# Product blocks moved between attention steps, and LRU output blocks taken two at a time

## What was changed

The numbers of product blocks per attention step are set anew (64 in all as before, the last two now in step 12). The transposes of the last pair's values, and ScalarE's copy of them, move from step 11 to step 13. ScalarE waits for two of its own copies before it reads them at step 11. In the second mixer the first three output pieces go through the heads by twos instead of six and then two, and VectorE makes the low halves of heads 0 and 1 ahead of the last scan, those of heads 2 and 3 ahead of the products of heads 4 and 5.

```diff
-PAIR_FILL = [6, 5, 5] + [6] * 8 + [0] * 7
+PAIR_FILL = [5, 5, 5, 6] + [5, 5, 6, 7] + [4, 4, 4, 6] + [2] + [0] * 5
...
                 fill_wide(PAIR_FILL[n] // 2)
                 if 1 <= n < ATTN_STEPS + 1:
                     turn(n - 1)
-                if n % 4 == 3 and n < 12:
-                    turn_v(n // 4 + 1)
+                if n in (3, 7, 13):
+                    turn_v({3: 1, 7: 2, 13: 3}[n])
                 fill_wide(PAIR_FILL[n] - PAIR_FILL[n] // 2)
...
-            for a, z in ((0, KT - 2), (KT - 2, KT)):
+            for a, z in ((0, 2), (2, 4), (4, 6), (6, KT)):
                 for p in range(first, first + 3):
                     out_blocks(p, a, z, range(KT), y1_hi, y1_lo)
...
-                if i == 3 and pair < 3:
-                    copy_v(pair + 1)
+                if n in (3, 7, 13):
+                    copy_v({3: 1, 7: 2, 13: 3}[n])
...
                 if n == 11:
+                    act.wait_ge(o_copied, 2)
                     y_high(4, ks[:, 0, :])
                     y_high(5, ks[:, 1, :])
...
             scan(6)
+            low(0)
+            low(1)
             scan(7)
             mixed(2)
             mixed(3)
-            low(0)
-            low(1)
             gate(6)
+            low(2)
+            low(3)
             mixed(4)
             mixed(5)
-            low(2)
-            low(3)
             gate(7)
```

## What the kernel has to compute

```python
def mixer_ab(h, w_in, conv_w, ln_g, ln_b, w_out):          # layer 0
    u_val, u_gate, q, k, v = jnp.split(h @ w_in, ...)
    ya = conformer_conv(u_val, u_gate, conv_w, ln_g, ln_b) # sigmoid gate, 31 taps, layer norm, silu
    yb = moba_attention(q, k, v)                           # 8 heads of 64, causal, alibi slopes
    return jnp.concatenate([ya, yb], axis=-1) @ w_out

def rg_lru(x, w_r, b_r, w_i, b_i, lam):
    r = jax.nn.sigmoid(einsum("bshi,hij->bshj", xb, w_r) + b_r)
    i = jax.nn.sigmoid(einsum("bshi,hij->bshj", xb, w_i) + b_i)
    log_a = -LRU_C * r * jax.nn.softplus(-lam)
    a, bx = jnp.exp(log_a), jnp.sqrt(-jnp.expm1(2.0 * log_a)) * (i * x)
    ...                                                    # h_t = a_t h_{t-1} + bx_t

def mixer_c(h, w_in, conv_w, conv_b, w_r, b_r, w_i, b_i, lam, w_out):   # layer 1
    gate, xr = jnp.split(h @ w_in, 2, axis=-1)
    xr = causal_depthwise_conv(xr, conv_w) + conv_b
    return (rg_lru(xr, ...) * jax.nn.gelu(gate)) @ w_out

def first_block(x, ...):
    for layer in range(2):
        x = x + mixer(rmsnorm(x, ...))                     # mixer_ab, then mixer_c
        x = x + sq_relu_mlp(rmsnorm(x, ...))
    return rmsnorm(x, final_norm)
```

## Where the time went without the edit

| what | us |
|---|---|
| median of 3 runs | 3024.77 (3021.19 to 3025.27) |
| profiled execution, its own time | 3023.52 |
| span of its profile | 3021.4 |
| TensorE matmul, VectorE, ScalarE, GpSimd busy | 2903.2, 1472.0, 997.1, 1370.8 |

### Profiler output for the unedited kernel

One profiled execution on the slowest core, in us unless ns is written; L12 is line 12 of the kernel. 1 busy time (PEld: TensorE's weight loads), 2 busy tenths in 40 slices (PEclk: granted clock), 3 DMA queues, 4 the chain that ended last, 5 costly groups with the idle time before them and its releaser, 6 DMA issues. The chain is left out here.

```text
span 3021.4 us, 46267 instructions
## 1 busy us (share of the span) xinstructions
PE 2903.2 (96%) x18790; PEld 2598.0 (86%) x18790; DVE 1472.0 (49%) x2412; ACT 997.1 (33%) x1476; POOL 1370.8 (45%) x1748
## 2 busy tenths in 40 slices
PE   9999999999999999989879999999998898999999
PEld 6778888877888889877779999999987788999999
DVE  6955222276422248975344444325876434444241
ACT  3453222354322233433333322224333333322221
POOL 5425645556555554422125545456442113554554
PEclk9989999999999999999999999999999999999999
DMA  5103332232233324213314233223322412332222
GB/s 171 63 31 102 98 97 91 78 104 90 91 92 98 98 84 141 71 53 89 94 51 134 85 91 91 91 80 97 99 70 64 107 50 96 113 91 91 91 91 71
DMA packets 124632, 271.25 MB, mean 90 GB/s; under 512 B 22808, under 2 KB 59032, under 8 KB 124184
## 3 DMA queue, kind: packets, MB, share of 16 engines
q1 hardware_dynamic: 73104, 246.05, 25.8%
q10 hardware_dynamic: 51336, 22.41, 2.7%
HBM read 250.35 MB, written 18.07 MB: 89 GB/s over the span
## 5 line engine op out<-in xcount | busy, mean ns | idle before, releaser
L615 POOL TENSOR_TENSOR w_lo<-w_raw,w_hi 128x256 fp32r<-128x256 f32 x1744 | 1370.6, 817 | 1633.5 <-ACT w_hi L1251 1633.0
L642 PE MATMUL acc<-n_hi,w_hi 128*128 128x264 f32 (+1 forms) x3104 | 783.8, 314 | 6.8 <-POOL w_lo L615 3.3
L642 PE MATMUL acc<-n_lo,w_hi 128*128 128x264 f32 (+1 forms) x3104 | 775.0, 312 | 0.0
L642 PE MATMUL acc<-n_hi,w_lo 128*128 128x264 f32 (+1 forms) x3104 | 772.8, 311 | 0.0
L1251 ACT ACTIVATE w_hi<-w_raw 128x1024 fp32r<-128x1024 f32 (+1 forms) x436 | 455.0, 1044 | 721.6 <-PE acc L642 624.9
L642 PEld LDWEIGHTS acc<-n_hi,w_hi 128*128 128x128 f32 x3104 | 508.2, 188 | 58.8 <-issue 17.6
L642 PEld LDWEIGHTS acc<-n_lo,w_hi 128*128 128x128 f32 x3104 | 506.3, 188 | 34.5 <-issue 2.6
L642 PEld LDWEIGHTS acc<-n_hi,w_lo 128*128 128x128 f32 x3104 | 506.4, 189 | 31.3
L2096 DVE TENSOR_TENSOR x<-x,acc 128x512 f32<-128x512 f32 (+1 forms) x144 | 100.0, 695 | 572.5 <-PE acc L642 524.9
L642 PE MATMUL acc<-hidden_lo,w_hi 128*128 128x264 f32 (+1 forms) x1216 | 345.3, 331 | 0.0
L642 PE MATMUL acc<-hidden_hi,w_hi 128*128 128x264 f32 (+1 forms) x1216 | 345.2, 331 | 0.0
(11 more groups left out here) (475 smaller groups left out, 3798.6 us busy)
## 6 DMA issues: line engine op xcount, KB each, us to landing
w_raw<-in_stream SPq DMA_DIRECT2D x420, 512.0 KB, 3.5
unit_blocks<-unit_scratch ACTq DMA_DIRECT2D x30, 256.0 KB, 5.0
w_raw<-in_stream SPq DMA_DIRECT2D x16, 384.0 KB, 3.1
unit_scratch<-unit_staged ACTq DMA_DIRECT2D x20, 256.0 KB, 2.8
saved_x<-x SPq DMA_DIRECT2D x2, 2112.0 KB, 8.5
x<-saved_x SPq DMA_DIRECT2D x16, 264.0 KB, 2.7
saved_gates<-root ACTq DMA_DIRECT2D x12, 264.0 KB, 2.1
unit_scratch<-unit_staged ACTq DMA_DIRECT2D x1, 2560.0 KB, 13.3
```

Source lines behind the costliest of these rows:

```text
L615: i = pool.tensor_tensor(wl[:, slot, s], raw[:, slot, s], wh[:, slot, s].bitcast(F32), ALU.subtract)
L642: last = pe.matmul(o, w[:, p % W_SLOTS, P * b:P * b + P], r, start=(b == 0 and i == 0), stop=(b == n - 1 and i == 2))
```

## A guess before measuring

The prediction took TensorE, busy 96% of the span, to bound the kernel. From 3024.8 us it subtracted 6 us for the second mixer and 2.5 us for the first, giving about 3016 us, range 3009 to 3023.

## On the chip

About level: a run takes 0.28% more time than it did.

The kernel became slower: 3033.34 us (3027.44 to 3035.08) against 3024.44 us for the kernel before in the same series. The ratio is 1.0028, with a 95% interval of 1.0018 to 1.0038. The prediction had been 3016 us, with a range of 3009 to 3023.

What follows compares the result with a forecast made beforehand.

Steps and rivals of the forecast that it cites:

- what the transposes of the values wait for in the first mixer: First mixer: the values' transposes would wait for pieces that have only just ended, some 1 us each.
- that TensorE never lacks weights in the second: Second mixer, output blocks: TensorE never lacks weights where the change acts, so time is won only at waits and slow running afterwards.
- The prediction's way to the other side: First mixer: TensorE meets VectorE's taps every step, the low clock enters attention, 12 us lost, 3031 us; chance of slower 0.06.
- The waits of 1.97 and 2.12 us behind the step that had no product blocks: First mixer, steps 11 and 12: eight blocks (5.6 us) now lie where TensorE waited and then lost about 3 us running slowly.
- The wait of 2.97 us ahead of the last transposes: First mixer, its last wait: 2.97 us and the slow clock behind it would stay.
- the mean's new wait for the last piece: First mixer: the mean would now wait some 1 us for a piece that has only just ended.
- the 2.5 us forecast: First mixer: 2.5 us gained in all, after small waits for VectorE return most of the time.
- the first low halves were there ahead of the end of the gate products: Second mixer: the first two low halves come about 4 us sooner, before TensorE's gate products end at 706.
- 6 us gained here: Second mixer: of 7.3 us lost to waits and slow matmuls, 6 us gained, leaving some 1 us of waits.
- The waits that the change was forecast to remove: Second mixer: output blocks' waits of 1.68, 2.34, 0.16 and 0.69 us for VectorE's low halves, all but some 1 us going.

## Afterwards

### Why the prediction was wrong

It forecast 3016 us, 8.5 us faster, and the kernel became 8.9 us slower (3024.44 to 3033.34). Two of its steps failed: what the transposes of the values wait for in the first mixer, and that TensorE never lacks weights in the second. Both mixers were forecast to gain, and both lost: with the first mixer's part alone the kernel took 3027.36 us, with the second's alone 3026.68, against 3022.88 for the kernel before. The losses, 4.5 and 3.8 us, add up to 8.3.

**The main cause in the first mixer: two value pieces now end one step too late.** The prediction said that the transposes of the values "now wait for pieces that have only just ended, some 1 us each". That is about the price of the emptying alone (0.68 us). It leaves out that VectorE works in program order: it reaches the emptying only behind the step before's convolution taps. With five blocks instead of six in step 0, 15 blocks and not 16 are done by the end of step 2, so the first value piece of the two (its last block is the sixteenth) ends in step 3. It used to be emptied right behind the row minima of step 2, ahead of that step's seven taps. Now it comes behind these seven taps (5.39 us) and two more row minima (0.68 us each). The next pair's piece ends with the fortieth block, of which 37 instead of 40 are done by the end of step 6, and it slipped in the same way. TensorE waited 3.06 us for the first piece and 3.49 us for the next, and then ran product blocks at the low clock, 0.63 us a matmul instead of 0.40. From one step's scores to the next, the two steps grew from 9.2 to 12.2 us and from 7.5 to 13.0 us; the second of them has one product block more (0.7 us). VectorE then idled in its turn, 3.15 and 2.52 us after the first wait, for products that TensorE had been kept from.

That it is the transposes' place, and not VectorE's load as a whole, is shown by the kernel in which they (with ScalarE's copies of them) stand one step later and nothing else is moved: 3018.64 us, 8.7 us less than the 3027.36 us with the first mixer's part alone. VectorE empties the piece just as late there, but TensorE's order has five product blocks, the values of an earlier step and the next scores ahead of the need, and the transposes did not wait at all. No kernel put the sixteenth and the fortieth block back instead, so that the slipped blocks brought the pieces there is read from the order of the instructions in the traces. The prediction's way to the other side (VectorE's taps met at every step, 12 us lost) named the right two engines and the wrong place: the loss stood at two instructions, and moving them removed it. That its 3031 us comes near the measured 3033.34 is luck, since it left the second mixer gaining.

**What held.** The waits of 1.97 and 2.12 us behind the step that had no product blocks went, as forecast. From the scores of step 11 to those of step 15 TensorE did eight more blocks (5.6 us) in 26.4 us instead of 25.6. The wait of 2.97 us ahead of the last transposes stayed (2.98 us), and the mean's new wait for the last piece, forecast at 1 us, came (1.02 us). With the transposes later the first mixer took 103.6 us by its trace, 1.8 to 3.2 us less than in the five traces with the old first mixer (105.4 to 106.8), which takes in the 2.5 us forecast. In the second mixer the first low halves were there ahead of the end of the gate products, as forecast (at 710.33, against 712.1 us).

**The main cause in the second mixer: weights that come too late.** The prediction counted 6 us gained here, and began with "where the change acts it never lacks weights". That was read from the kernel before, where each output piece does six blocks (4.2 us) before the next is touched. Two facts of the change break it together. By twos, the second piece is wanted 1.4 us after the first begins. And by putting the low halves of heads 0 and 1 first, VectorE finishes head 2 later; ScalarE waits 6.00 us for that head (4.20 us before) and only then makes the high half of the second piece's weights, which GpSimd needs for the low half. TensorE waited 5.36 and 3.44 us for GpSimd and ran at the low clock behind both, 0.63 us a matmul. The waits that the change was forecast to remove, 4.9 us in all for VectorE's low halves, were indeed removed.

Each half of this part alone shows no cost: blocks by twos alone took 3021.15 us against 3022.88, VectorE's order alone 3020.97 against 3023.35, and in the traces the stage took 52.7 and 52.9 us (before: 52.9; both together: 56.7). With both, and the high half of the second piece's weights made ahead of head 2, it took 53.1 us and the kernel 3024.08 us against 3023.35, level with before. So the added loss is the place of the weights in ScalarE's order; the 6.1 us of waits left there follow GpSimd's pace, 4.8 us a piece, against 1.4 us of work for two blocks. I had expected 5 to 7 us back and not 3.6: the waits of 2.2 us that I expected there come out with 3.67 us a piece, as GpSimd needed for the second piece in the kernel after. Its pace differs with the place: 2.81 us for the piece at 719.07 in the kernel before.

The Trainium skill, page "PSUM — Partial Sum Buffer", section "Engine vs sequencer instructions", says that the queues of ScalarE, VectorE and GpSimd are strictly first in, first out. The trace agrees at both places: 3.06 us behind VectorE's taps, 6.00 us on ScalarE ahead of the weights.

What is left open: the first mixer's part alone lost 6.8 us of its stage by its trace but 4.5 us by the medians. In that trace the last output matmul of the second mixer starts 7.3 us later than before (766.2 against 758.9), and the whole span is 4.1 us longer (3025.5 against 3021.4), so some 3 us came back behind the place of the change, in instructions that are the same in both. The interval of the medians, 1.8 to 7.6 us, holds either number; why the later instructions ran faster in that execution is not shown.

### What to carry to other kernels

When work is moved between the steps of an interleaved schedule, look for the step in which each result is finished *and emptied*: a count that shifts by one block can put an emptying behind a whole batch of filler on the emptying engine, and the price is what is left of that batch when the result is wanted, not the emptying. When blocks are reordered so that several weight pieces are open at once, look up when each piece is wanted and which instruction stands ahead of its preparation on every engine of the chain; "never lacks weights" holds for the old order only. Two changes that are each neutral can be slower together when one makes a thing later and the other wants it sooner, so price them as a pair.

### What the runs showed of the hardware

Nearly the same waits do not always bring the low clock. In the second mixer as it was before, TensorE waits 4.9 us in all and then runs twelve matmuls at 0.63 us, the lower of the clock's two levels (granted clock 0.83 in 700 to 720 us). In the kernel with the transposes later, with the same instructions in the second mixer and 5.7 us of waits, the longest 2.33 us, no matmul of the stage's outputs took over 0.51 us (granted clock 1.00), and the stage took 51.5 us instead of 52.9. So about 1.4 us of one stage can differ between two traces of the same instructions.

VectorE's operations with two inputs in SBUF can take longer while GpSimd works. In the kernel after, the product `lru_in<-lru_in,lru_b` took 1.16 us at 701.63, while GpSimd was at work (697.88 to 703.38), and 0.68 us at 706.17, in a pause of GpSimd. But it took 0.68 us at 699.35 too, inside the same work of GpSimd, so not every such operation is slowed:

```profile
699.35 0.68 DVE L2172 TENSOR_TENSOR lru_in<-lru_in,lru_b 128x512 f32<-128x512 f32 x1
...
701.63 1.16 DVE L2172 TENSOR_TENSOR lru_in<-lru_in,lru_b 128x512 f32<-128x512 f32 x1
...
706.17 0.68 DVE L2172 TENSOR_TENSOR lru_in<-lru_in,lru_b 128x512 f32<-128x512 f32 x1
...
708.02 2.31 DVE L2182 TENSOR_TENSOR lru_lo<-lru_in,lru_hi 128x512 fp32r<-128x512 f32 x2
```

The low halves of heads 0 and 1 took 2.31 us for two where the kernel before took 1.28: moved ahead, they fell into GpSimd's work on a piece (707.34 to 712.07). GpSimd's four operations from 697.88 to 703.38 took 1.38 us each, where four took 0.70 each at 719.07 in the kernel before, so it may be GpSimd that is slowed instead; no run here separates the two. The Trainium skill, page "GPSIMD Engine Reference", section "Specifications", says that GpSimd shares its SBUF interfaces with VectorE and contends with VectorE instructions that have two SBUF inputs. The trace agrees at 701.63, with 1.16 against 0.68 us.
